# Unrolled layer loop, another order of the first loads, and an end of its own for the last layer

**Profiler page.** One profiled execution on the slowest core, in us unless ns is written; L12 is line 12 of the kernel. 1 busy time (PEld: TensorE's weight loads), 2 busy tenths in 40 slices (PEclk: granted clock), 3 DMA queues, 4 the chain that ended last, 5 costly groups with the idle time before them and its releaser, 6 DMA issues.

```text
span 1668.0 us, 30337 instructions
## 1 busy us (share of the span) xinstructions
PE 1570.3 (94%) x10508; PEld 1548.6 (93%) x10508; DVE 1111.6 (67%) x1580; ACT 712.0 (43%) x1053; POOL 681.7 (41%) x708
## 2 busy tenths in 40 slices
PE   6999999987999999999899999999889999999993
PEld 6999998977998999999899999898789989999993
DVE  5655437999985755535775553589998766555367
ACT  5333334424454433434643343343445544334354
POOL 2755104468321555501365540237653317553013
PEclk9999999999999999999999999999999999999996
DMA  5445433333443444532344453233344335454321
GB/s 186 168 151 188 157 126 102 127 101 127 142 145 118 149 151 150 214 139 85 108 150 144 146 197 142 97 128 126 102 143 139 131 113 179 151 185 172 121 77 57
DMA packets 52015, 230.83 MB, mean 138 GB/s; under 512 B 3408, under 2 KB 3536, under 8 KB 47568
## 3 DMA queue, kind: packets, MB, share of 16 engines
q1 hardware_dynamic: 51056, 226.60, 39.7%
q10 hardware_dynamic: 864, 3.04, 0.5%
HBM read 226.58 MB, written 3.04 MB: 138 GB/s over the span
## 4 chain that ended last, share of the span: by engine, by line
PE 70%; DVE 18%; issue 7%; ACT 2%; DMA 1%; POOL 1%; DVEq 1%; SPq 0%; POOLq 0%; ACTq 0%
PE ps L349 23%; PE ps L350 22%; PE ps L351 22%; DVE w_lo_sb L831 6%; DVE cc L984 4%; DVE ssq L843 2%; DVE x_lo L872 1%; POOL f L1330 1%; PE ps L415 1%; PE ps L423 1%; DVE ga L865 1%; DMA raw<-in_w_short 1%; DVE ga L916 1%; ACT w_hi_sb L558 1%; DMA raw<-in_w_f_up 1%
## 5 line engine op out<-in xcount | busy, mean ns | idle before, releaser
L349 PE MATMUL ps<-x_hi,w_hi_sb 128*128 128x320 f32 x2432 | 765.3, 315 | 47.8 <-DVE w_lo_sb L831 33.7
L350 PE MATMUL ps<-x_lo,w_hi_sb 128*128 128x320 f32 x2432 | 756.0, 311 | 0.0
L351 PE MATMUL ps<-x_hi,w_lo_sb 128*128 128x320 f32 x2432 | 755.8, 311 | 0.0
L831 DVE TENSOR_TENSOR w_lo_sb<-raw,w_hi_sb 128x1024 fp32r<-128x1024 f32 (+1 forms) x390 | 561.8, 1441 | 257.3 <-ACT w_hi_sb L558 256.7
L558 ACT ACTIVATE w_hi_sb<-raw 128x1024 fp32r<-128x1024 f32 (+1 forms) x396 | 438.4, 1111 | 607.0 <-PE ps L351 509.2
L349 PEld LDWEIGHTS ps<-x_hi,w_hi_sb 128*128 128x128 f32 x2432 | 460.6, 189 | 63.8 <-issue 37.5
L350 PEld LDWEIGHTS ps<-x_lo,w_hi_sb 128*128 128x128 f32 x2432 | 461.1, 190 | 0.2
L351 PEld LDWEIGHTS ps<-x_hi,w_lo_sb 128*128 128x128 f32 x2432 | 460.7, 189 | 0.0
L351 PE MATMUL ps<-mid_hi,w_lo_sb 128*128 128x320 f32 x704 | 217.4, 309 | 0.0
L349 PE MATMUL ps<-mid_hi,w_hi_sb 128*128 128x320 f32 x704 | 217.4, 309 | 0.0
L350 PE MATMUL ps<-mid_lo,w_hi_sb 128*128 128x320 f32 x704 | 217.4, 309 | 0.0
(11 more groups left out here) (142 smaller groups left out, 1397.0 us busy)
## 6 DMA issues: line engine op xcount, KB each, us to landing
raw<-in_w_f_up SPq DMA_DIRECT2D x90, 1024.0 KB, 5.3
raw<-in_w_f_dn SPq DMA_DIRECT2D x32, 1408.0 KB, 6.0
raw<-in_w_gate SPq DMA_DIRECT2D x24, 1024.0 KB, 5.3
raw<-in_w_out SPq DMA_DIRECT2D x12, 1024.0 KB, 5.3
raw<-in_w_glu SPq DMA_DIRECT2D x8, 1024.0 KB, 5.4
raw<-in_w_short SPq DMA_DIRECT2D x8, 1024.0 KB, 5.3
raw<-in_w_wo SPq DMA_DIRECT2D x8, 1024.0 KB, 5.3
raw<-in_w_pg SPq DMA_DIRECT2D x8, 1024.0 KB, 5.3
```

The lines of the kernel that those rows point to most:

```text
L349: pe.matmul(out, whi, rhs_hi, start=start, stop=False, skip_group_check=True)
L350: pe.matmul(out, whi, rhs_lo, start=False, stop=False, skip_group_check=True)
L351: return pe.matmul(out, wlo, rhs_hi, start=False, stop=stop, skip_group_check=True)
L831: dve.tensor_tensor(w_lo_sb[:, j, 0:n], raw[:, j, 0:n], w_hi_sb[:, j, 0:n].bitcast(F32), ALU.subtract).then_inc(w_lo, 1)
```

**Old kernel.**

| what | before |
| --- | --- |
| median time | 1671.33 us |
| span of the profiled execution | 1668.0 us |
| busy share of TensorE, VectorE, ScalarE, GpSimd | 94%, 67%, 43%, 41% |
| chain that ended last, by engine | PE 70%, DVE 18%, issue 7%, ACT 2%, DMA 1%, POOL 1% |
| TensorE busy between 26 and 250 us | 224.0 of 224.0 us |
| granted clock, 1620 to 1640, 1640 to 1650, 1650 to 1668 us | 0.90, 0.67, 0.50 |
| one w_hi split on ScalarE (L558), mean | 1111 ns |
| one w_lo split on VectorE (L831), mean | 1441 ns (1.24 us at the start) |
| one addition of squares on VectorE (L843), mean | 547 ns |
| first use of the first half of x, on ScalarE, released by its DMA | 5.35 us |
| instruction fetches by DMA (two queues) | 95 packets, 1.19 MB |

**Computes.**

```python
def rmsnorm(x, g):
    xf = x.astype(jnp.float32)
    y = xf * lax.rsqrt(jnp.mean(xf * xf, axis=-1, keepdims=True) + EPS)
    return (y * g.astype(jnp.float32)).astype(x.dtype)

def swiglu(x, wg, wu, wd):
    return (jax.nn.silu(x @ wg) * (x @ wu)) @ wd

# in trunk, for each layer i:
        f = swiglu(rmsnorm(h, P['g_f1_pre'][i]), P['w_f1_gate'][i], P['w_f1_up'][i], P['w_f1_down'][i])
        h = h + 0.5 * rmsnorm(f, P['g_f1_post'][i])
        mo, a1, a2, a3 = mixer(rmsnorm(h, P['g_mix_pre'][i]), bpool[i], bsc[i], bcf[i], pos0, P, i)
        h = h + rmsnorm(mo, P['g_mix_post'][i])
        f = swiglu(rmsnorm(h, P['g_f2_pre'][i]), P['w_f2_gate'][i], P['w_f2_up'][i], P['w_f2_down'][i])
        h = h + 0.5 * rmsnorm(f, P['g_f2_post'][i])
        gate = jax.nn.sigmoid(rmsnorm(h, P['g_ple_pre'][i]) @ P['w_ple_gate'][i])
        h = h + rmsnorm((p[i] @ P['w_ple_proj'][i]) * gate, P['g_ple_post'][i])
# after the layers:
    return rmsnorm(h, P['g_final']), ...
```

**Change tried.** The loop over layers is written out on every engine. The parameters come in three pieces, the gain of the first norm first; the first pair comes as half block 0, half block 1, and the other two together, with the halves of x between. The first pair's products run half block by half block. In the last layer the loads, the splits and the x for a following layer are left out; VectorE alone updates h, ScalarE squares each tile into a buffer of its own, TensorE sums the eight squares by matmuls that accumulate, and the outputs read the spread norm from PSUM. Two of the four stores of y are issued by SyncE.

```diff
+        END_SQ = [ssq[:, :]] + [bg[:, i, :] for i in range(WT)] + [cc[:, i, :] for i in range(WT - 1)]
+        ENDB = 2
...
             def load_x(c):
                 k = slice(c * (DT // 2), (c + 1) * (DT // 2))
-                sp.dma_start(h[:, k, :], x.rearrange("p (k t) -> p k t", t=T)[:, k, :]).then_inc((loaded, loaded_rest)[c], 16)
-
-            load_x(0)
-
-            def load_pair(L, ph, pair, layer=None):
+                sp.dma_start(h[:, k, :], x.rearrange("p (k t) -> p k t", t=T)[:, k, :]).then_inc(x_in[c], 16)
+            def load_first(halves, signal):
+
+                n = HALF["f1_up"]
+                src = streams["f1_up"][halves[0] // 2, :, :].rearrange("p (h n) -> p h n", h=2)
+                at = halves[0] % 2
+                sp.dma_start(raw[:, halves[0]:halves[-1] + 1, 0:n], src[:, at:at + len(halves), :]).then_inc(signal, 16)
...
+            sp.dma_start(pars[:, FIRST_G:FIRST_G + DT], par[:, FIRST_G:FIRST_G + DT]).then_inc(gain_in, 16)
+            load_x(0)
+            load_first([0], first_raw_in)
             load_x(1)
-            with sp.Fori(0, DEPTH) as L:
+            load_first([1], raw_in[0])
+            load_first([2, 3], raw_in[1])
+            sp.dma_start(pars[:, 0:FIRST_G], par[:, 0:FIRST_G]).then_inc(pars_in, 16)
+            sp.dma_start(pars[:, COUNTS:NPAR], par[:, COUNTS:NPAR]).then_inc(pars_in, 16)
+            for L in range(DEPTH):
...
-                load_pair(L + 1, "f1_up", 0, layer=DEPTH - 1)
+                if L + 1 < DEPTH:
+                    load_pair(L + 1, "f1_up", 0)
+
+            for c in (0, 2):
+                sp.wait_ge(y_ready, 2 * c + 2)
+                sp.dma_start(y[:, 2 * c * T:(2 * c + 2) * T],
+                             f[:, 2 * c:2 * c + 2, :].rearrange("p k t -> p (k t)")).then_inc(stored, 16)
+            sp.wait_ge(stored, 16 * (DEPTH + 1 + 4))
...
+            def very_first_pair():
+
+                for j in range(4):
+                    wait_half(0, "f1_up", 0, j)
+                    for k in range(DT):
+                        if j == 0:
+                            pe.wait_ge(x_ready, k + 1)
+                        if j == 3 and k == DT // 2:
+                            sums(0, None)
+                        if j == 3 and k == DT - 1:
+                            spread(0, None)
+                        mm = products(ps[:, FIRST_BANKS[j], 0:T], j, k * P, x_hi[:, k, :], x_lo[:, k, :], k == 0, k == DT - 1)
+                    mm.then_inc(halves_done, 1)
+
+            def last_sums():
+
+                for m in range(DT):
+                    pe.wait_ge(squared, v_sq(DEPTH, None, m))
+                    for t in range(3):
+                        n = min(P, (T if m else TPAD) - t * P)
+                        mm = pe.matmul(ps[0:n, ENDB, t:t + 1], END_SQ[m][:, t * P:t * P + n], ones[:, 0:1],
+                                       start=m == 0 and t == 0, stop=m == DT - 1, skip_group_check=True)
+                mm.then_inc(stat_full, 1)
+
             pe.wait_ge(const_ready, 6)
-            with pe.Fori(0, DEPTH) as L:
-                first_pair(L, "f1_up", L * NX, None)
...
-            sums(DEPTH, None)
+            last_sums()
...
+            act.wait_ge(gain_in, 16)
+            n = HALF["f1_up"]
             for m in range(DT):
                 if m == 0:
-                    act.wait_ge(loaded, 32)
+                    act.wait_ge(x_in[0], 16)
                 if m == DT // 2:
-                    for j in range(4):
-                        split(0, "f1_up", 0, j)
-                    act.wait_ge(loaded_rest, 16)
+                    act.wait_ge(first_raw_in, 16)
+                    act.activation(w_hi_sb[:, 0, 0:n], raw[:, 0, 0:n], ACT.Copy).then_inc(w_hi, 1)
+                    act.wait_ge(x_in[1], 16)
                 act.activation(x_hi[:, m, :], h[:, m, :], ACT.Copy,
                                scale=pars[:, FIRST_G + m:FIRST_G + m + 1]).then_inc(xhi_ready, 1)
-                if m >= 2:
-                    act.wait_ge(summed, m - 1)
-                act.activation(sq[:, m % 2, :], h[:, m, :], ACT.Square).then_inc(squared, 1)
-            with act.Fori(0, DEPTH) as L:
+            for j in (1, 2, 3):
+                if j < 3:
+                    act.wait_ge(raw_in[j // 2], 16)
+                act.activation(w_hi_sb[:, j, 0:n], raw[:, j, 0:n], ACT.Copy).then_inc(w_hi, 1)
+                if j < 3:
+                    for m in range((j - 1) * (DT // 2), j * (DT // 2)):
+                        if m >= 2:
+                            act.wait_ge(summed, m - 1)
+                        act.activation(sq[:, m % 2, :], h[:, m, :], ACT.Square).then_inc(squared, 1)
+            for L in range(DEPTH):
+                tap_of_3 = iter(range(1, CK))
+                nxt_layer = (L + 1, "f1_up", 0) if L + 1 < DEPTH else None
...
-                last_output(gate[:, DT - 1, :], L, "post4", DT - 1, 1, "g_ple_post", (L + 1, "f1_up", 0))
-                chase(L, 3, "pre4", "g_next")
+                last_output(gate[:, DT - 1, :], L, "post4", DT - 1, 1, "g_ple_post", nxt_layer)
+                if nxt_layer:
+                    chase(L, 3, "pre4", "g_next")
+            for m in range(DT):
+                act.wait_ge(h_ready, DEPTH * 4 * DT - DT + m + 1)
+                act.activation(END_SQ[m][:, 0:T], h[:, m, :], ACT.Square).then_inc(squared, 1)
             finish_root(DEPTH, None)
-            keep_rb(DEPTH, None)
-            for c in range(4):
+            for c in (1, 3):
...
-                if m == 0:
-                    dve.wait_ge(loaded, 32)
                 if m == DT // 2:
-                    for j in range(4):
-                        split(0, "f1_up", 0, j)
-                    dve.wait_ge(loaded_rest, 16)
+                    split(0, "f1_up", 0, 0)
                 dve.wait_ge(xhi_ready, m + 1)
                 dve.scalar_tensor_tensor(x_lo[:, m, :], h[:, m, :], pars[:, FIRST_G + m:FIRST_G + m + 1],
                                          x_hi[:, m, :].bitcast(F32), ALU.mult, ALU.subtract).then_inc(x_ready, 1)
-                add_square(0, None, m, m % 2)
-            with dve.Fori(0, DEPTH) as L:
+            for j in (1, 2, 3):
+                split(0, "f1_up", 0, j)
+                if j < 3:
+                    for m in range((j - 1) * (DT // 2), j * (DT // 2)):
+                        add_square(0, None, m, m % 2)
+            dve.wait_ge(pars_in, 32)
+            for L in range(DEPTH):
+                todo = iter(TAPS)
+                nxt_layer = (L + 1, "f1_up", 0) if L + 1 < DEPTH else None
...
-                boundary(L, 3, "b4", "post4", "pre4", "g_next", (L + 1, "f1_up", 0))
+                if nxt_layer:
+                    boundary(L, 3, "b4", "post4", "pre4", "g_next", nxt_layer)
+            invert(DEPTH - 1, "post4")
+            dve.wait_ge(bc_full, v_stat(DEPTH - 1, "post4"))
+            steps = DEPTH * 4 * DT - DT
+            for m in range(DT + 1):
+                if m < DT:
+                    if m >= len(STEP):
+                        dve.wait_ge(h_ready, steps + m - len(STEP) + 1)
+                    if m in (0, DT - 1):
+                        dve.wait_ge(f_out, v_f(DEPTH - 1, 3, m if m else DT - 2))
+                    dve.tensor_tensor(STEP[m % len(STEP)], f[:, m, :], bc, ALU.mult).then_inc(step_t, 1)
+                if m:
+                    dve.wait_ge(step_t, steps + m)
+                    dve.tensor_tensor(h[:, m - 1, :], h[:, m - 1, :], STEP[(m - 1) % len(STEP)], ALU.add).then_inc(h_ready, 1)
             invert(DEPTH, None)
-            dve.wait_ge(rb_ready, DEPTH * 4 + 1)
-
+            dve.wait_ge(bc_full, v_stat(DEPTH, None))
             for m in range(DT):
                 c = COL["g_next"] + m
-                dve.scalar_tensor_tensor(f[:, m, :], h[:, m, :], cur[:, c:c + 1], rb[:, :], ALU.mult, ALU.mult).then_inc(y_ready, 1)
+                dve.scalar_tensor_tensor(f[:, m, :], h[:, m, :], cur[:, c:c + 1], bc, ALU.mult, ALU.mult).then_inc(y_ready, 1)
...
-                wait_alone(w_lo, v_half(L, "pg", 1, 3) + 4)
-                for j in range(3):
-                    pool.wait_ge(w_hi, v_half(L + 1, "f1_up", 0, j))
-                    n = HALF["f1_up"]
-                    pool.tensor_tensor(w_lo_sb[:, j, 0:n], raw[:, j, 0:n], w_hi_sb[:, j, 0:n].bitcast(F32),
-                                       ALU.subtract).then_inc(w_lo, 1)
-                update_h(L, 3)
+                if L + 1 < DEPTH:
+                    wait_alone(w_lo, v_half(L, "pg", 1, 3) + 4)
+                    for j in range(3):
+                        pool.wait_ge(w_hi, v_half(L + 1, "f1_up", 0, j))
+                        n = HALF["f1_up"]
+                        pool.tensor_tensor(w_lo_sb[:, j, 0:n], raw[:, j, 0:n], w_hi_sb[:, j, 0:n].bitcast(F32),
+                                           ALU.subtract).then_inc(w_lo, 1)
+                    update_h(L, 3)
 
 
 def _tiles(w, rows, cols):
```

(53 more changed lines are left out.)

**Effect.**

| | before | after |
| --- | --- | --- |
| median time | 1671.56 us (1669.96 to 1671.85, 4 runs) | 1648.22 us (1646.56 to 1648.44, 4 runs) |
| span of the profiled execution | 1668.0 us | 1646.2 us |
| that execution's own time | not given | 1648.12 us |
| first TensorE product | 14.53 us | 9.57 us |
| last weight product done, to the end of the span | 37.2 us | 24.1 us |

A forecast was written before the change was run, and what follows sets the result against it. The prediction took TensorE to be close to full between the two ends of the span, so the change acts at the ends. It summed 5 + 14 + 1 = 20 us off 1671.33, giving 1651 us, range 1643 to 1659.

The forecast's parts named there:

- 5 us at the start: Before TensorE's first product: it needs one half block instead of four, starting at about 9.4 instead of 14.53 us.
- 14 at the end: Behind the last weight product: no next-layer splits, earlier sums, shorter way to the first output; about 14 us saved.
- 1 from unrolling: Layer loop: wait values become constants and one jump is dropped, about 1 us saved.
- 3 us of waits: Before the last sums: without GpSimd's splits stretching VectorE's additions, the sums start about 3 us earlier.
- 1.4 of clock: Last sums: TensorE, idle for less, probably stays at its upper clock, six matmuls in 0.72 instead of 1.44 us, twice.
- forecast at 10.2 us: First step to first output: VectorE operations 6.9, last square and sum 1.5, root, reciprocal and spread 1.8 us.
- the lower clock: End: if TensorE falls to it, eight sums of 1.44 us set the pace and some 6 us of 11 are lost.
- 11 of the chain: First step to first output: about 10.2 us instead of 21.1, so 11 us saved.
- The estimate of 6.7 us for the landing of the first half block: Start: half of x and one half block, with the gain about 1.2 MB, landed at about 6.7 us.
- The way to the other side: Whole kernel: longer program doubles TensorE's 20 instruction waits (23 us), about 1674 us; slower by over 0.2%: chance 0.03.

**Why the prediction was right, and which of its terms were off.**

The prediction was 1651 us, within 1643 to 1659; measured were 1648.22 us, from 1671.56. The forecast was the sum of three terms: 5 us at the start, 14 at the end, 1 from unrolling.

**Main cause: the last layer's own end.** The changed kernel with the whole old end put back took 1661.38 us, so the new end is worth 13.2 us of the 23.3 (to within the 0.7 us by which the kernel before differed between the two measurements). The traces give 13.1 (37.2 us from the last weight product to the end before, 24.1 after). Some 5.0 of them are the splits for a layer that does not exist: with those splits and their loads alone put back, the kernel took 1653.25 us. They cost through VectorE, whose operations of 0.48 us took 2.45 and 2.64 us beside GpSimd's subtractions, and through TensorE, which idled 3.8 us instead of 1.1 and then ran the sums at half its pace. The prediction had put this part at 4.4 us up to the first step (3 us of waits, 1.4 of clock); the traces show 4.27. The other 8.1 us (1661.38 less 1653.25) are the shorter chain behind it: no x for a next layer, no GpSimd in the steps, no copy of the norm to SBUF, squares summed by TensorE. What each of these gives was not tested alone.

**The step that was mis-sized in the end.** The stretch from the first operation of the last update of h (the first step) to the first output of y was forecast at 10.2 us, with TensorE probably staying at its upper clock; it took 12.40 us, so 8.74 us were saved and not 11. The sixteen VectorE operations went as forecast: the last ended at 1633.86, 6.5 us after the first began, against 6.9. The last square and its sum took 3.8 us against 1.5, root, reciprocal and spread 2.1 against 1.8. But TensorE's granted clock fell from 1.00 to 0.50 at about 1632 us (from 2.4 to 1.2 GHz), while the sums kept it busy in every microsecond. The last square was done at 1634.36 and the root began at 1637.68, where one sum at the upper clock takes 0.7 us: about 2.6 us lost, and 0.7 more in the spread (1.54 us against 0.88). The prediction had priced the lower clock, as a case of some 6 us; the fall came halfway and cost about half. Its three pieces for the end (3 us of waits, 1.4 of clock, 11 of the chain) add up to 15.4 us, of which it entered 14 without naming a term for the rest, so that the forecast of the end came within 1 us of the 13.1 measured is in part luck.

**The start was right.** Forecast were a first product at about 9.4 us and 5 us saved; measured were 9.57 us and 4.96. Later half blocks were never waited for: TensorE is busy in all of every microsecond from 10 to 27 us, and the root of the first norm came 5.0 us sooner too. The estimate of 6.7 us for the landing of the first half block is neither shown nor refuted: ScalarE took it up at 7.15 us, as soon as it was through with x_hi. With the two splits of 1.1 and 1.2 us that estimate gives 9.0 us and not the 9.4 forecast; the difference happens to be what the wait for ScalarE cost. The new start was not run alone.

**Unrolling was worth more than 1 us.** The loop written out alone took 1665.29 us against 1670.84, 5.5 us less. In its trace the jump itself is worth 1.6 us: VectorE stood still for 2.89 us between the last addition of one layer and the copy of the next layer's parameters, which made the reciprocal and the spread of the norm late. The trace before shows four packets of instructions moved by DMA from 840.9 to 842.5 us, as the gap began, and none there once the loop is written out. Another 3.7 us of that trace are the granted clock in the output projection of the mixer, 0.97 before and 1.00 there. In the trace of the full change, and of the three others with the loop written out, the clock is 0.97 again; in that of the full change the middle of the kernel gives 3.8 us: 1.6 at the jump, 0.8 in the first layer's last sublayer (its sums took 0.83 us instead of 1.44), the rest in pieces of under 0.4 us. Why the clock differs between the kernels was not isolated, so how much of unrolling's 5.5 us comes with it each time stays open. The terms do not add up either: start and unrolling together gave 9.5 us, less than 5.0 and 5.5. The way to the other side that the prediction named, more waits for instructions in a longer program, did not show: besides the start, TensorE's weight loads waited for issue 12 times, 14.6 us in all, against 20 times and 23.0 us.

The waits of TensorE's weight loads after the change (us in total, times, longest us); the longest of them is the wait for the first product:

```profile
PEld ps L371 <- issue: 24.1, 13, 9.5
```

**What to carry to other kernels.**

Look in the last turn of a loop for work done for a turn that never comes: here the splits for it cost 5.0 us, in large part through an engine that seemed idle, since GpSimd's subtractions stretched VectorE's operations, and these sat on the path to the end. Begin with the smallest piece that lets the critical engine start, as long as the later pieces are made faster than it uses them. When one engine's chain is shortened, price the next one at its worst clock: the eight sums on TensorE became the end of the stretch once the clock had fallen, when one took about 1.26 us (three in 3.79) and VectorE and ScalarE handed over a tile every 0.8.

**What the runs showed of the hardware that was not expected.**

A loop's jump cost VectorE 2.89 us of standing still, not its own short time. The profile shows four packets of instructions brought in by DMA as the gap begins and none there without the loop, which points to a fetch; for which engine, and how much of the 2.89 us it fills, is not shown.

TensorE's granted clock fell to half while its records show it busy all the time, with float32 sums of one output column: from 1627 to 1637 us every microsecond is 1.00 busy, and the clock goes from 1.00 to 0.50 at about 1632. With the next layer's splits put back the same was seen at about 1638 us, eight microseconds into work without a pause, and with a matmul of 320 columns after each tile's sums at about 1634.3. In the changed kernel TensorE had paused for 1.06 and 0.56 us shortly before 1627. Whether the small matmuls or something before them brings the clock down was not isolated. The Trainium skill ("TensorE: Matmul & The Clock Gate", the section "What's actually happening") has two levels of the clock, 2.4 and 1.2 GHz, and both appear here: six of those matmuls in 0.71 and in 1.15 to 1.44 us.
